# Prologue of a two-block kernel in another order: modulation pairs around the first filter heads, spectra by parity, input loaded last

## What was changed

The same work is done in another order. SyncE loads slabs 0 and 1 first, then constants, `w4` and `delta`, then the transform table, slabs 2 and 3, and only then the input x. TensorE multiplies mods_0 behind h3, where x_parts stood; then the heads of order 0, mods_1, two even spectra of order 0, the heads of order 1, and the rest of the spectra with the even ones ahead of the odd ones; x_parts, modc_0 and norm_x come among them. A spectrum waits only for the two filter tiles of its parity, and VectorE makes the tiles of order 0 even ones first. On ScalarE the squares of x move behind the decays and the squares of the context ahead of the spectra of order 1. VectorE combines four spectra and splits the k weights ahead of the normed input. The squares of x get another place in memory.

```diff
+FILTER_ORDER = ((0, 1, 2, 3), (0, 2, 1, 3))
...
-    j += ["h1", "h2", "h3"]
+    j += ["h1", "h2", "h3", "mods_0"]
     pairs = [[f"h4_{o}_{t}_{d}" for d in range(2) for t in T_ORDER[2 * i:2 * i + 2]] for o in range(2) for i in range(2)]
-    j += ["x_parts"] + pairs[0] + pairs[1] + ["norm_x", "mods_0"] + pairs[2] + pairs[3]
-    for n, (o, c, m) in enumerate(SPECTRA):
-        j += [f"KE{c}_{o}_{m}"]
-        if n == 1:
-            j += ["mods_1"]
-        j += [f"KO{c}_{o}_{m}"]
-        if n == 1:
-            j += ["modc_0"]
+    ke, ko = ([[f"K{e}{c}_{o}_{m}" for c in ("re", "im") for m in range(2)] for o in range(2)] for e in "EO")
+    j += pairs[0] + pairs[1] + ["mods_1"] + ke[0][:2] + pairs[2] + pairs[3] + ke[0][2:] + ko[0]
+    j += ["x_parts", "modc_0", ke[1][0], "norm_x"] + ke[1][1:] + ko[1]
     j += ["norm_ctx"]
     j += [f"k_{m}" for m in range(HEADS)] + [f"kct_{t}" for t in range(2)]
...
-        x_sq = tiles(16, 8)
-        x_parts = tile(16)
+        x_sq = tiles(25, 8)
+        x_parts = tile(33)
...
             load(par[:], io["params"], "par")
-            load(xin, io["xT"].rearrange("(k p) t -> p k t", p=P), "x")
-            load(con[:], io["consts"], "con")
-            load(neg_taps[:], tables["neg_taps"], "neg_taps")
...
+            slab("mod", 0, io["w_mod"], 0)
+            slab("mod", 1, io["w_mod"], 512)
+            load(con[:], io["consts"], "con")
+            load(neg_taps[:], tables["neg_taps"], "neg_taps")
             for e in range(2):
                 load(w4[64 * e:64 * e + 64, :], io["hy_w4"], "w4")
             load(delta, io["delta"].partition_broadcast(P), "delta")
-            slab("mod", 0, io["w_mod"], 0)
-            slab("mod", 1, io["w_mod"], 512)
             load(Kdft, tables["dft_k"].rearrange("(t p) f -> p t f", p=P), "dft_k")
             slab("mod", 2, io["w_mod"], 1024)
             slab("mod", 3, io["w_mod"], 1536)
+            load(xin, io["xT"].rearrange("(k p) t -> p k t", p=P), "x")
             load(lam_in, io["lam"].partition_broadcast(P).rearrange("p (a d) -> p a d", a=4), "lam")
             load(ctxT, io["ctxT"].rearrange("(k p) t -> p k t", p=P), "ctx")
             load(tiles(82, 2), io["rope"].rearrange("(a p) t -> p a t", p=P), "rope")
...
                 end(ins)
-            input_parts()
+
+            def modulation_pair(n):
+
+                ps = begin(f"mods_{n}")
+                for s in (2 * n, 2 * n + 1):
+                    ins = modulation_slab(ps, s)
+                end(ins)
+
+            modulation_pair(0)
+
+            def filter_heads(o, i):
+
+                for d in range(2):
+                    for t in T_ORDER[2 * i:2 * i + 2]:
+                        ps = begin(f"h4_{o}_{t}_{d}")
+                        e = t // 2
+                        end(mm(ps[:], hT[2][halves[e], P * (t % 2):P * (t % 2) + P],
+                               w4[halves[e], 512 * (2 * o + d):512 * (2 * o + d) + 512], start=True, stop=True))
+
+            def spectrum(parity, o, c, m):
+
+                pe.wait_ge(sem("filter_ready"), NT * o + max(FILTER_ORDER[o].index(2 * parity + t) for t in range(2)) + 1)
+                src = (Psum_f if c == "re" else Diff_f)[o]
+                f0 = (256 if c == "im" else 0) + P * m
+                ps = begin(f"K{'EO'[parity]}{c}_{o}_{m}")
+                for t in range(2):
+                    ins = mm(ps[:], Kdft[:, 2 * parity + t, f0:f0 + P], src[:, 2 * parity + t, :], start=t == 0, stop=t == 1)
+                end(ins)
+
             pe.wait_ge(sem("sin_done"), 3)
             loaded(pe, "w4", 2)
-            for o in range(2):
-                for i in range(2):
-                    for d in range(2):
-                        for t in T_ORDER[2 * i:2 * i + 2]:
-                            ps = begin(f"h4_{o}_{t}_{d}")
-                            e = t // 2
-                            end(mm(ps[:], hT[2][halves[e], P * (t % 2):P * (t % 2) + P],
-                                   w4[halves[e], 512 * (2 * o + d):512 * (2 * o + d) + 512], start=True, stop=True))
-                if o == 0:
+            for i in range(2):
+                filter_heads(0, i)
+            modulation_pair(1)
+            loaded(pe, "dft_k")
+            for m in range(2):
+                spectrum(0, 0, "re", m)
+            for i in range(2):
+                filter_heads(1, i)
+            for m in range(2):
+                spectrum(0, 0, "im", m)
+            for o, c, m in SPECTRA[:4]:
+                spectrum(1, o, c, m)
+            input_parts()
+            all_modulation_columns()
+            for n, (o, c, m) in enumerate(SPECTRA[4:]):
+                spectrum(0, o, c, m)
+                if n == 0:
                     input_squares()
-                    modulation_pair(0)
-            loaded(pe, "dft_k")
-            for n, (o, c, m) in enumerate(SPECTRA):
-
-                pe.wait_ge(sem("filter_ready"), NT * (o + 1))
-                src = (Psum_f if c == "re" else Diff_f)[o]
-                f0 = (256 if c == "im" else 0) + P * m
-                for parity in range(2):
-                    if (n, parity) == (1, 1):
-                        modulation_pair(1)
-                    ps = begin(f"K{'EO'[parity]}{c}_{o}_{m}")
-                    for t in range(2):
-                        ins = mm(ps[:], Kdft[:, 2 * parity + t, f0:f0 + P], src[:, 2 * parity + t, :], start=t == 0, stop=t == 1)
-                    end(ins)
-                if n == 1:
-                    all_modulation_columns()
+            for o, c, m in SPECTRA[4:]:
+                spectrum(1, o, c, m)
 
             norm_sum("norm_ctx", CTX)
...
                 act.wait_ge(sem("sin_arg"), n + 1)
                 A(hT[n][:, 0:256], sin_u[:, 0:256], ACT.Sin).then_inc(sem("sin_done"), 1)
-                if n == 1:
-                    loaded(act, "x")
-                    input_square(range(KD))
 
             def mod_rows_out(s):
...
             loaded(act, "neg_taps")
 
-            def decays(o):
-
-                for i in range(8 * o, 8 * o + 8):
-                    if i == 2:
-
-                        full(act, "x_parts")
-                        free(A(x_parts, PS[jobs["x_parts"] % 8][:], ACT.Copy, scale=1.0 / 32), "x_parts")
-                    if i == 6:
-                        norm_factor("norm_x")
-                    if i == 10:
-                        copy(mod_row[0], "mods_0", PS[jobs["mods_0"] % 8][:])
-                    t, d = T_ORDER[i // 2 % 4], i % 2
-                    if i >= 2:
-
-                        evicted(act, f"h4_{(i - 2) // 8}_{T_ORDER[(i - 2) // 2 % 4]}_{d}")
...
                 copy(dst[:, m, :], f"KE{c}_{o}_{m}", PS[jobs[f"KE{c}_{o}_{m}"] % 8][:])
 
-            for o in range(2):
-                decays(o)
-            for pair in SPECTRA[:2]:
-                spectrum_out(*pair)
+            def decay(i):
+
+                o, n, d = i // 8, i // 2 % 4, i % 2
+                if i >= 2:
+                    evicted(act, f"h4_{(i - 2) // 8}_{FILTER_ORDER[(i - 2) // 8][(i - 2) // 2 % 4]}_{d}")
+                A(dec[d], delta[:, 512 * (2 * o + d):512 * (2 * o + d) + 512], ACT.Exp,
+                  scale=neg_taps[:, FILTER_ORDER[o][n]:FILTER_ORDER[o][n] + 1]).then_inc(sem("dec_ready"), 1)
+
+            def context_squares(tiles_):
+
+                loaded(act, "ctx")
+                for k in tiles_:
+                    square_tile("norm_ctx", k, ctxT[:, k, :], CTX)
+
+            for i in range(16):
+                decay(i)
+                if i == 3:
+                    copy(mod_row[0], "mods_0", PS[jobs["mods_0"] % 8][:])
+                if i == 9:
+                    for pair in SPECTRA[:2]:
+                        spectrum_out(*pair)
+                if i == 11:
+                    loaded(act, "x")
+                    input_square(range(2))
+                if i == 13:
+                    input_square(range(2, 4))
+            spectrum_out(*SPECTRA[2])
+            input_square(range(4, 6))
+            spectrum_out(*SPECTRA[3])
+            input_square(range(6, KD))
+            context_squares(range(3))
+            split_w("k", 0, (0,))
+            context_squares(range(3, 5))
+            full(act, "x_parts")
+            free(A(x_parts, PS[jobs["x_parts"] % 8][:], ACT.Copy, scale=1.0 / 32), "x_parts")
+            split_w("k", 0, (1,))
+            context_squares(range(5, 6))
+            norm_factor("norm_x")
+            context_squares(range(6, 7))
+            spectrum_out(*SPECTRA[4])
+            context_squares(range(7, KD))
             act.wait_ge(sem("lam_sum"), 1)
             A(lam[:, 0:2], lam[:, 0:2], ACT.Exp).then_inc(sem("lam_exp"), 1)
             def high_inputs(tiles_):
@@ -1725,14 +1759,12 @@
                     act.wait_ge(normed, norms["norm_x"][0] + k + 1)
                     split_x(hx1_hi[:, k, :], hx1[:, k, :], mod[:, k, 0:1])
 
-            high_inputs(range(4))
-            spectrum_out(*SPECTRA[2])
-            high_inputs(range(4, KD))
```

(64 more changed lines are left out.)

## The program it belongs to

```python
mod_x = silu(c) @ w_mod + b_mod            # first 2048 columns: shift and scale of hx and hc
mod_c = silu(c_ctx) @ w_mod + b_mod

hx = rmsnorm(x, norm_mix) * (1 + sc_a) + sh_a      # x: 512 tokens x 1024
hc = rmsnorm(ctx, norm_mix) * (1 + csc_a) + csh_a  # ctx: 256 tokens
k_x = hx @ w_in[:, 512:1024]               # first large product of the kernel
...
h = sin(freq * (z @ w1 + b1))              # three sine layers, 64 wide
h = sin(freq * (h @ w2 + b2))
h = sin(freq * (h @ w3 + b3))
h = (h @ w4) * exp(-t * deltas)            # filter heads: 512 x (2 orders x 2 directions x 512)
k_full = concatenate([h[:, :, 0], 0, h[:0:-1, :, 1]])
k_f = rfft(k_full)                         # spectra, used much later in the long convolution
```

## Baseline

| | before |
|---|---|
| time, median of 3 | 1685.37 us (1684.92 to 1685.61) |
| the profiled execution | 1684.08 us, span 1682.3 us |
| mean granted TensorE clock | 0.994 of full |
| PE busy | 1630.9 us, 97% of the span |
| VectorE (DVE) busy | 987.5 us, 59% |
| ScalarE (ACT) busy | 691.6 us, 41% |
| HBM read | 170.63 MB |

### Profiler output for the unedited kernel

How to read it: one execution, slowest core, us unless ns; L and a number is a source line. 1 busy time by engine, 2 the same in 40 slices (tenths; PEclk the granted TensorE clock), 3 DMA queues, 4 the chain that set the end, 5 groups by cost and what they waited for, 6 DMA issues and landing times.

```text
span 1682.3 us, 18849 instructions
## 1 busy us (share of the span) xinstructions
PE 1630.9 (97%) x7214; PEld 1271.2 (76%) x7214; DVE 987.5 (59%) x1375; ACT 691.6 (41%) x1038; POOL 142.8 (8%) x152
## 2 busy tenths in 40 slices
PE   5999999999999999999999999999999999999997
PEld 2588765677888888888888786568877888888885
DVE  6985787775544334446788696665534553535252
ACT  4521465224443123336554588836434322212131
POOL 0221000252000000013000000222000100000001
PEclk9999999999999999999999999999999999999999
DMA  9544114423132333223341022335111322222221
GB/s 317 185 160 145 47 51 150 151 101 99 53 100 88 104 109 100 81 89 106 111 143 71 26 76 93 99 129 203 50 50 51 111 90 100 101 100 100 100 100 50
DMA packets 113833, 176.13 MB, mean 105 GB/s; under 512 B 3995, under 2 KB 56795, under 8 KB 113244
## 3 DMA queue, kind: packets, MB, share of 16 engines
q1 hardware_dynamic: 109452, 160.28, 28.2%
q0 software_dynamic: 4304, 14.81, 2.7%
HBM read 170.63 MB, written 4.46 MB: 104 GB/s over the span
## 4 chain that ended last, share of the span: by engine, by line
PE 81%; DVE 9%; ACT 4%; DMA 3%; issue 2%; SPq 1%; DVEq 0%; ACTq 0%
PE bank L899 17%; PE bank L901 16%; PE bank L900 16%; PE bank L936 6%; PE bank L937 6%; PE bank L941 5%; DMA weight_slots<-in_w_mod 2%; PE bank L1209 2%; PE bank L1129 1%; PE bank L1141 1%; PE bank L1339 1%; DVE weight_slots_lo L2363 1%; PE bank L1424 1%; DVE arena L2904 1%; PE bank L1536 1%
## 5 line engine op out<-in xcount | busy, mean ns | idle before, releaser
L3235 POOL TENSOR_TENSOR arena<-arena 128x512 f32<-128x512 f32 (+1 forms) x56 | 76.1, 1367 | 954.9 <-ACT arena L1641 951.1
L901 PE MATMUL bank<-hx_hi,weight_slots_lo 128*128 128x512 f32 x320 | 124.7, 390 | 0.0
L3190 DVE TENSOR_TENSOR weight_slots_lo<-weight_slots,weights_hi 128x2048 fp32r<-128x2048 f32 x30 | 67.4, 2289 | 96.6 <-ACT weights_hi L2322 96.6
L2322 ACT ACTIVATE weights_hi<-weight_slots 128x2048 fp32r<-128x2048 f32 x30 | 55.8, 1908 | 163.7 <-DMA weight_slots<-in_w_up 116.4
L1610 ACT ACTIVATE weights_hi<-weight_slots 128x2048 fp32r<-128x2048 f32 (+2 forms) x46 | 77.2, 1723 | 91.6 <-DMA weight_slots<-in_ffn_w_down 57.7
L900 PE MATMUL bank<-xn_lo,weights_hi 128*128 128x512 f32 x288 | 112.1, 389 | 0.0
L899 PE MATMUL bank<-sq_hi,weights_hi 128*128 128x512 f32 x256 | 99.6, 389 | 0.0
L900 PE MATMUL bank<-sq_lo,weights_hi 128*128 128x512 f32 x256 | 99.6, 389 | 0.0
L901 PE MATMUL bank<-sq_hi,weight_slots_lo 128*128 128x512 f32 x256 | 99.6, 389 | 0.0
L1596 ACT ACTIVATE arena<-bank 128x512 f32<-128x512 f32 (+2 forms) x99 | 49.0, 532 | 93.1 <-PE bank L901 46.4
L2363 DVE TENSOR_TENSOR weight_slots_lo<-weight_slots,weights_hi 128x2048 fp32r<-128x2048 f32 (+2 forms) x36 | 70.4, 1990 | 28.1 <-ACT weights_hi L1610 28.1
(11 more groups left out here) (451 smaller groups left out, 4091.5 us busy)
## 6 DMA issues: line engine op xcount, KB each, us to landing
weight_slots<-in_w_in SPq DMA_DIRECT2D x24, 1024.0 KB, 7.3
weight_slots<-in_ffn_w_up SPq DMA_DIRECT2D x22, 1024.0 KB, 6.6
weight_slots<-in_w_up SPq DMA_DIRECT2D x16, 1024.0 KB, 6.6
weight_slots<-in_w_down SPq DMA_DIRECT2D x16, 1024.0 KB, 6.4
weight_slots<-in_w_mod SPq DMA_DIRECT2D x14, 1024.0 KB, 10.0
arena<-in_w_mod POOLq DMA_DIRECT2D x32, 256.0 KB, 3.3
weight_slots<-in_w_out SPq DMA_DIRECT2D x8, 1024.0 KB, 7.5
weight_slots<-in_w_xkv SPq DMA_DIRECT2D x8, 1024.0 KB, 7.4
```

The source lines that it names most:

```text
L901: return mm(ps, ll, rh, start=False, stop=stop)
L2322: A(W_hi[:, s % 2, a:b], W[:, s % 2, a:b], ACT.Copy).then_inc(w_hi, 1)
L3190: V.tensor_tensor(W_lo[:, s % 2, a:b], W[:, s % 2, a:b], W_hi[:, s % 2, a:b].bitcast(F32), ALU.subtract).then_inc(w_lo, 1)
L3235: G.tensor_tensor(acc, acc, sq[i % 2][:, 0:width], ALU.add).then_inc(sq_added, 1)
```

## A guess before measuring

The load queue, then TensorE behind it, bound the prologue: -5.4 + 15.1 = +9.7 us, less a 0.75 wait, about +8.9 at k, nearly all carried to the end. Forecast 1694 us, range 1689.5 to 1699.5.

## Timing with the edit

New time over old: 1.0022, so close to no change.

The changed kernel is slower: 1689.53 us against 1685.61 us for the kernel before (medians of 15 runs each), a ratio of 1.0022 with a 95% interval of 1.0016 to 1.0029. Measured again later, it took 1690.08 us against 1685.24 us, ratio 1.0026 (1.0017 to 1.0036). The profiled execution took 1691.36 us, with a span of 1689.5 us.

A forecast was written before the change was run, and what follows sets the result against it.

The forecast's parts named there:

- the work behind the pair: Prologue, TensorE behind mods_1: second eight heads 3.70, three spectra 5.71, input's sum of squares 4.53, norm_x 1.12; 15.1 us more.
- the shift was carried to the end: From k on: everything later follows TensorE, so nearly all of about +8.9 us at the start of k reaches the end.
- the second modulation pair stands ahead of other work: Prologue: TensorE stands at mods_1 for some 10 us after the first heads, and work listed behind it cannot start.
- The gain from loading the input later: Prologue load queue: input's 2,048 KB leaves ahead of slab 3, 5.4 us at 388 GB/s; mods_1 ends near 42.9, not 48.3.
- a wait of 0.75: TensorE's wait at the last before the k product, 0.75 us, which may vanish and was taken off the sum.
- the sum of squares of the input: TensorE, prologue: 4.53 us, before free under the third sine layer, now counted behind mods_1.
- the rival, that later waits absorb the shift: Behind k: waits on loads and other engines absorb the 8.9 us, ending at 1684 us; within 0.2% had chance 0.09.

## Afterwards

### Why the prediction had the direction and not the size

**The outcome.** The prediction said 1694.0 us, 8.6 us more than before. The measured medians differ by 3.9 us (ratio 1.0022, interval 1.0016 to 1.0029). At the start of the first large product, k, it said 8.9 us more; the traces show 6.0 (79.29 us instead of 73.30), and 5.1 between the second profiles of the two kernels. Direction and mechanism held; the size was over twice too large, in two steps: the work behind the pair was priced too high, and the shift was carried to the end in full.

**The main cause, as predicted: the second modulation pair stands ahead of other work in TensorE's fixed list.** The step was that the pair waits for its last slab while heads and spectra, which need nothing of it, stand behind it. In the changed kernel slab 3's products begin at 39.35 us, and from the pair's end at 42.99 us TensorE works with next to no wait until the k product at 79.29 us, which began at 73.30 before. With the pair alone moved behind two spectra and the second heads, k began at 75.60 us and the ratio to the kernel before fell from 1.0022 to 1.0007 (0.9998 to 1.0016): 3.7 of the 6.0 us are the place of the pair. With extra products on TensorE that pushed the pair's end back by 5.7 us, k began 5.6 us later and the ratio rose to 1.0057, some 5.9 us more.

**The gain from loading the input later, put at 5.4 us: right in sum by luck, as two errors cancelled.** The pair ended 5.28 us earlier (42.99 instead of 48.27). Slab 3's products began 7.0 us earlier (39.35 instead of 46.35), 1.6 us more than the input's bytes gave. By the DMA view 14.93 MB had moved when slab 3's products began before (at 46.35 us), and 12.42 MB after (at 39.35). Of the 2.51 MB between them 2.10 are the input. The loads listed ahead of slab 3 are otherwise the same, so the other 0.41 MB, by estimate 1.1 us at 388 GB/s, are loads listed behind it that had already moved when its last bytes landed. The last half microsecond stays open. Against this gain, the slab's 8 products took 3.64 us instead of 1.92, which the prediction did not foresee: TensorE, half idle from 28 to 40 us, was granted 1.2 GHz. When products of no use kept it busy, the same 8 took 1.92 us.

**The work behind the pair, put at 15.1 us more: here the forecast failed.** From the pair's end to k it was 25.03 us before and 36.30 after, 11.3 us more; the forecast was 15.1 less a wait of 0.75, so 14.3. Of the 3.1 us between them, 2.6 are one term: the sum of squares of the input, taken at the 4.53 us of its row, ran in 1.92. Before, its 8 products were fed one tile at a time by ScalarE's squares. That is read from ScalarE's timeline in the kernel before, and from the waits of TensorE's weight loads from 16 to 21 us (us in total, times, longest):

```profile
15.13 4.25 ACT L1671 ACTIVATE arena<-arena 128x512 f32<-128x512 f32 x8
PEld bank L1009 <- ACT arena L1671: 2.6, 7, 0.8
```

Eight squares took 4.25 us, and within TensorE's row of 4.53 us the weight loads waited for them seven times, 2.6 us in all; the row was the duration of the feed. Once the squares were there beforehand, only TensorE's own 1.92 us was left. The row stood without a releaser beside it, since the waits lay inside the merged group; but the modulation, 16 records of the same shape (128*32 with 128x512), stood at 1.92 us in the same trace. The remaining 0.5 us lie in the other groups and were not followed up.

**From k to the end, put at nearly all of the shift: it held in the traces and was too much for the medians.** From the start of k to the end it took 1609.0 and 1608.1 us in two executions before, 1610.2 and 1609.1 in two after. So the rival, that later waits absorb the shift, is refuted for those executions. But the medians differ by only 3.9 us in one measurement and 4.8 in the other, against 5.1 to 6.0 at the start of k. The two profiled executions before (1684.08 and 1684.13 us) lie 1.5 and 1.3 us under the medians of their kernel (1685.61 and 1685.38), and the first one after (1691.36) lies 1.8 over its median.

The record has the mean granted clock of most executions, and the times follow it: on one chip the kernel before averaged 1684.1 us at 0.995 (5 executions), 1686.4 at 0.993 (3) and 1689.0 at 0.989 (3). The profiled executions before stand at 0.994 and 0.995. In the changed kernel the four windows from 28 to 44 us alone take 0.004 off the mean, by estimate, so 0.991 there answers to 0.995 before; its ten executions at 0.991 averaged 1689.5 us, 5.4 more than the five before at 0.995 (three on a second chip averaged 1683.9), as the start of k says. So the medians probably lie closer because a median execution of the kernel before has more stretches at the low clock elsewhere than its profiled ones. Where these stretches lie was not traced.

**A rival that fell: the late filters.** The change also loads the filters' weights and decays behind two modulation slabs, so that VectorE's filters began at 26.63 us instead of 22.30. With these loads put first again, and the first pair behind the first heads, they began at 22.29 us, but k at 80.08, and the ratio rose to 1.0041 (1.0027 to 1.0055). They are not the main cause; they count only once the pair is out of the way.

**What stays open.** With the pair alone put back, k was still 2.3 us late: the chain of waits ran through the load of the decays' constants (`delta`), the filters and the two first spectra, which took 6.09 us at the low clock. With the filters' loads first as well these spectra took 3.67 us, but k began at 76.18 us (ratio 1.0012, 1.0002 to 1.0021). There slab 3 landed at 43.39 us, ScalarE waited 11.18 us for the input, which is loaded last, and the chain of waits ran through the input. So the remainder is bound up with the order of the loads as a whole. Whether it goes with the input loaded earlier, or with its squares behind all decays, no run tried.

### What to carry to other kernels

In a fixed in-order list, place an operation by when its operand lands, not by when its result is wanted: here moving one pair of products ahead of its last load cost more than loading that operand 7.0 us earlier gained. Before pricing moved work by its row, find out what fed it: a matmul group as long as its producer's group (4.53 us beside 4.25 us of squares) is likely to shrink when the operands are ready, and a row of the same shape elsewhere in the trace (1.92 us here) says to what. And where a change leaves TensorE half idle, count the low clock behind it as a cost: 1.72 us here.

### What the runs showed of the hardware that was not expected

Several short waits close together halved TensorE's speed for the work behind them. In the changed kernel TensorE stood for 2.24, 2.80 and 1.69 us between 27 and 39 us, the granted clock read 0.70, 0.50, 0.50 and 0.60 in four windows from 28 to 44 us (0.50 is 1.2 GHz), and 8 products of the pair took 3.64 us; with TensorE kept busy over that stretch they took 1.92 us. A single longer wait in the kernel before left the work behind it at full speed in one execution and slowed it in another:

```profile
31.78 1.92 PE L960 MATMUL bank<-weight_slots,silu_c 128*32 128x512 f32 x16 [3.26 <-DMA weight_slots<-in_w_mod]
32.45 2.92 PE L960 MATMUL bank<-weight_slots,silu_c 128*32 128x512 f32 x16 [3.44 <-DMA weight_slots<-in_w_mod]
```

The Trainium skill, "TensorE: Matmul & The Clock Gate", section "What's actually happening", says that the throttled clock is the default and that activity releases it; the trace agrees, with 3.64 us against 1.92.

Products that use only half of the array's rows took as long as products that use all of them; products that alternated between the halves took about half. Eight heads, alternating between rows 0 to 63 and 64 to 127, took 3.70 us, 0.46 us each; 14 products of the same size, all on rows 0 to 63, took 12.28 us, 0.88 us each, and 14 products of the spectra, on all 128 rows, took 12.18 us. I had reckoned with 0.46 for the 14, and so the attempt to hold the clock overshot by 5.7 us. The 14 also wrote one bank with one weight, where the heads changed both; which of these differences matters was not separated. The Trainium skill, "TensorE: Matmul & The Clock Gate", section "Part 3: Packing small matmuls — row/col tiling", says that products on different groups of rows run side by side in the array; the rows of the heads and of the 14 agree with that.
